# Seven block products instead of eight in three steps of the middle chunks of three projections

## The chip, the cores and the metric

The kernel runs on one core of one Trainium2 chip. The metric is device time in microseconds, the median of repeated executions. TensorE does the matmuls, ScalarE (ACT in the rows) and VectorE (DVE) prepare operands and take results out of the PSUM banks, GpSimd (POOL) and SyncE (SP) issue DMAs.

## The reference, cut to what matters

One block of 256 tokens and width 2048 passes two layers. In the first layer three projections stand in a row after the attention:

```
y_a = einsum('bsc,cd->bsd', sigmoid(o_a) * h_a * silu(z_a), w_a)
y_b = einsum('bsc,cd->bsd', o_b * silu(z_b), w_b)
y = sigmoid(g_a) * y_a + sigmoid(g_b) * y_b
return x + einsum('bsd,de->bse', y, w_out)
```

In the second layer `w_out_2` closes the mixing part, followed by a residual addition and the MLP:

```
y = concatenate([y_f, y_a], axis=-1)
h = h + einsum('bse,ed->bsd', y, w_out[layer])
```

w_b, w_out and w_out_2 are 2048 x 2048 in float32. The three multiply a [256, 2048] activation.

## The kernel before, in words

**Numbers in two halves.** Each float32 operand is split into a rounded part (`w_hi`, `a_hi`) and a remainder (`w_lo`, `a_lo`). A block product is three matmuls of 128 x 128 by 128 x 512: hi by hi, hi by lo, lo by hi.

**Weights.** All weights lie in DRAM as one stream of units of 1 MB, in the order of use. SP loads unit after unit into four places of `raw`. A unit is cut into pieces of two 512-column blocks (`WHERE`). For each piece, in `split`, ScalarE writes the rounded part into one of four places of `w_hi` once TensorE has left that place (`w_used`), VectorE then writes the remainder into `w_lo` (`w_rest`), and TensorE waits for that. Both engines run four pieces ahead of TensorE. `pieces(n, slot)` does n pieces, and after each of them the extra work that `slot(j)` names; TensorE has slots of the same numbers. Each engine works strictly in the order written.

**A chunk** is 512 output columns of a projection: `project` runs 8 pieces (16 tiles of the inner dimension), 12 matmuls each, for two token tiles into two of the four banks `proj`. A projection of 2048 columns is four chunks, which use the banks in turns. After a chunk VectorE reads the banks: in w_b it multiplies by the second gate and adds (`y * sigmoid(ga) + bank * sigmoid(gb)`), in w_out and w_out_2 `add_chunk` adds the residual. ScalarE makes the four gate sigmoids of a chunk in slot 6, into `stg` and `stg2`.

**Turning the activation.** The result of one projection is transposed on TensorE as the operand of the next: six groups in slots 1 to 6 of the last chunk (`turn_tail`), two in slots 2 and 3 of the next projection's first chunk (`turn_head`); ScalarE takes the rounded part and VectorE the remainder.

**Pairs.** Seven pairs of chunks in the input projection and the MLP's down projection run otherwise already. A pair is two chunks at once, in 8 steps of two inner tiles. A plain step has 8 block products in two pieces. A sum step (`sum_step`) forms the same with 7 products, from sums of weight blocks (`sum_weights`, on VectorE, put behind the remainder of the first piece of the unit before) and sums of activation blocks; its unit gives four pieces, of 2, 1, 2 and 2 products. Results lie in four banks `whole` and four banks `mixed`, so that a pair needs all eight banks; `join_mixed` and `join_whole` put them together on VectorE. In the input projection two of eight steps are sum steps; their activation sums (`sum_x`, rounded in `round_x_sums`) are formed once, chunks ahead, for all seven pairs.

Of the kernel before, what the change touches and what calls it, by code (L numbers as in the profile page):

```python
# [13 lines left out]
P = 128  # L14
TOK, TT = 256, 2
# [28 lines left out]

UNITS_IN = 1 + 4 * 6
# [14 lines left out]
SUMS_IN = 2 * PAIRS_IN  # L60

# [105 lines left out]
def build(nc, stream, x_in, consts_in, early_in, params_in, pos_in, dft_in, alibi_in, fg_in, wf_in, z_store, ga_store, gb_store,  # L167
# [6 lines left out]
    with ctx:  # L174
# [65 lines left out]
        m_lo = place("m_lo", [P, KT, TOK], f32r, 128)  # L240
        w_hi_end = place("w_hi_end", [P, RING, PIECE], f32r, 64)
# [31 lines left out]
        drain = {2: stg2[:, 1, :], 3: stg[:, 0, :], 0: stg2[:, 0, :], 1: stg[:, 1, :]}  # L273
        x_of["k1"] = x_of["k3"] = stg
# [69 lines left out]
        def w_sums(i):  # L344

            if i < 2 * 5:
                return w_sum_vo[:, i % 2, :]
            return (w_sum_z if i < SUMS_IN else w_sum)[:, i % 2, :]

# [147 lines left out]
        def _(pool):  # L497
# [57 lines left out]
            pool.wait_ge(gated, GATED_IN + 8)  # L555
# [6 lines left out]
            for q in range(PAIRS):  # L562
# [8 lines left out]
                for i, o in enumerate(END_ORDER):  # L571
                    pool.wait_ge(part_read, 5 * (PAIRS_IN + q) + 2 + i)
# [8 lines left out]
        def _(pe):  # L581
# [211 lines left out]
            def end_step(kt, whole, hi, lo):  # L793

                pe.wait_ge(w_rest, piece.at(2))
                for o in END_ORDER:
# [3 lines left out]
                    if o != END_ORDER[-1]:  # L800
# [170 lines left out]
            projection(b_head, b_before, y_tail)  # L971

            r_tail, r_head, r_before = turn(nat, lambda g: pe.wait_ge(res_ready, 2 * (g // 2 + 1)))
            projection(y_head, y_before, r_tail)
# [118 lines left out]
            projection(mix_slot, mix_before, m_tail)  # L1093
# [49 lines left out]
            def pair(q):  # L1143

                whole, mixed = parts[q % 2], parts[1 - q % 2]
                if q:
                    pe.wait_ge(part_read, 5 * (PAIRS_IN + q - 1) + 1)
                else:
                    pe.wait_ge(t_by_dve, by_dve.at())
                for step in range(STEPS):  # L1150
                    if q % 2 == 0:
                        pe.wait_ge(m_rest, up.at() - UP_CHUNKS + step + 1)
                    if step == SUM_AT[0]:
                        if q % 2 == 0:
                            pe.wait_ge(proj_read, chunk.at() * 2)
                        else:
                            pe.wait_ge(part_read, 5 * (PAIRS_IN + q))
# [10 lines left out]
            sums.add(len(GROUPS_IN))  # L1168
            for n in range(N_SLABS):
                for c in range(UP_CHUNKS):  # L1170
                    up.add()
                    if n and c < 2:
                        pe.wait_ge(part_read, 5 * (PAIRS_IN + 2 * n - 1) + (3, 5)[c])
# [7 lines left out]
                else:  # L1181
                    pe.wait_ge(part_read, 5 * (PAIRS_IN + PAIRS - 1) + 1)
# [7 lines left out]
        def _(act):  # L1190
# [352 lines left out]

            act.wait_ge(g_in[0], 16)
            act.wait_ge(g_in[1], 16)
            for c in range(4):
                def slot(j, c=c):
                    if c == 0:
                        turn_head(j)
# [1148 lines left out]
```

## Time and profile before

| | |
|---|---|
| median of 3 runs | 2102.2 us (2101.98 to 2102.29) |
| profiled execution | 2102.65 us, span 2100.8 us |
| TensorE busy (PE) | 2081.2 us, 99% of the span |
| VectorE busy (DVE) | 1451.9 us, 69% |
| ScalarE busy (ACT) | 1119.6 us, 53% |
| chain that ended last | PE 95%, DVE, DMA, ACT and issue 1% each |

The span is that of the profiled execution, from the first to the last instruction; its time holds a little around the span. Busy time counts the length of rows, which may overlap on TensorE.

### The profile page before, as it was taken

The numbers are of one execution on the slowest core, as the hardware profiler recorded it, in microseconds if no ns is written. First come the engines' busy times: TensorE is split into PE (matmuls) and PEld (weight loads), VectorE is DVE, ScalarE is ACT, GpSimd is POOL, SyncE is SP. The second block draws the span as 40 slices with busy tenths as digits, with TensorE's granted clock in tenths as the row PEclk, the third lists the DMA queues.
The fourth block names the chain that finished last, engine by engine and source line by source line (L and its number), as shares of the span: only waits on it lengthen the run. The fifth ranks groups of instructions, "written<-read, shape, count | busy, mean of one in ns | idle before, by whom it ended". The sixth has DMA issues, their size and how long they took to land.

```text
span 2100.8 us, 25106 instructions
## 1 busy us (share of the span) xinstructions
PE 2081.2 (99%) x10038; PEld 1749.1 (83%) x10038; DVE 1451.9 (69%) x1892; ACT 1119.6 (53%) x1465; POOL 69.2 (3%) x84
## 2 busy tenths in 40 slices
PE   8999999999999999999999999999999999999998
PEld 6888888888888888888888888888888888888886
DVE  5977788875555776556554455466896896797794
ACT  5455555555444675554444454454564565465463
POOL 0000000000000020000000000000010000000000
PEclk9999999999999999999999999999999999999999
DMA  7555555465465544365744542455476477567564
GB/s 273 180 190 193 199 193 208 182 243 195 175 219 198 189 154 168 127 234 199 297 180 181 184 177 101 160 201 180 177 236 229 170 231 240 180 215 255 183 212 132
DMA packets 61845, 411.80 MB, mean 196 GB/s; under 512 B 6816, under 2 KB 7200, under 8 KB 14624
## 3 DMA queue, kind: packets, MB, share of 16 engines
q1 hardware_dynamic: 53648, 380.61, 50.5%
q0 software_dynamic: 7648, 28.84, 4.9%
q8 instruction: 80, 1.31, 0.2%
q10 hardware_dynamic: 432, 0.73, 0.1%
q14 instruction: 37, 0.30, 0.0%
HBM read 392.59 MB, written 8.39 MB: 191 GB/s over the span
## 4 chain that ended last, share of the span: by engine, by line
PE 95%; DVE 1%; DMA 1%; ACT 1%; issue 1%; SPq 0%; POOLq 0%; POOL 0%; ACTq 0%; DVEq 0%
PE proj L637 15%; PE proj L639 15%; PE proj L638 15%; PE proj L1110 11%; PE proj L1114 6%; PE proj L750 4%; PE proj L752 4%; PE proj L751 4%; PE tbank L751 2%; PE tbank L750 2%; PE tbank L752 2%; PE tbank L596 2%; PE bank_a L750 1%; PE bank_a L752 1%; PE bank_a L751 1%; PE bank_b L752 1%
## 5 line engine op out<-in xcount | busy, mean ns | idle before, releaser
L1789 DVE TENSOR_TENSOR w_lo<-raw,w_hi 128x1024 fp32r<-128x1024 f32 x628 | 741.4, 1195 | 502.0 <-ACT w_hi L1221 494.8
L1221 ACT ACTIVATE w_hi<-raw 128x1024 fp32r<-128x1024 f32 x628 | 642.9, 1036 | 705.9 <-PE proj L639 466.0
L637 PE MATMUL proj<-w_hi,a_both 128*128 128x512 f32 x1280 | 513.3, 401 | 0.0
L639 PE MATMUL proj<-w_hi,a_both 128*128 128x512 f32 x1280 | 500.8, 391 | 0.0
L638 PE MATMUL proj<-w_lo,a_both 128*128 128x512 f32 x1280 | 499.4, 390 | 0.0
L639 PEld LDWEIGHTS proj<-w_hi,a_both 128*128 128x128 f32 x1280 | 240.7, 188 | 51.7
L638 PEld LDWEIGHTS proj<-w_lo,a_both 128*128 128x128 f32 x1280 | 241.3, 189 | 47.5
L637 PEld LDWEIGHTS proj<-w_hi,a_both 128*128 128x128 f32 x1280 | 241.1, 188 | 46.7
L1110 PE MATMUL proj<-a_both,w_hi 128*128 128x512 f32 x672 | 160.6, 391 | 0.3 <-DVE a_both L1835 0.3
L1110 PEld LDWEIGHTS proj<-a_both,w_hi 128*128 128x128 f32 x672 | 123.6, 188 | 24.4 <-DVE a_both L1835 0.5
L1789 DVE TENSOR_TENSOR w_lo_deep<-raw,w_hi_deep 128x1024 fp32r<-128x1024 f32 x86 | 98.3, 1164 | 47.6 <-ACT w_hi_deep L1221 47.4
L1221 ACT ACTIVATE w_hi_deep<-raw 128x1024 fp32r<-128x1024 f32 x86 | 84.3, 1011 | 76.0 <-PE proj L1114 55.6
L1114 PEld LDWEIGHTS proj<-a_both,w_lo 128*128 128x128 f32 x672 | 86.3, 191 | 3.3
L1114 PE MATMUL proj<-a_both,w_lo 128*128 128x256 f32 x672 | 87.3, 283 | 0.0
L1110 PE MATMUL proj<-a_both,w_hi_deep 128*128 128x512 f32 x352 | 84.1, 391 | 0.0
L1110 PEld LDWEIGHTS proj<-a_both,w_hi_deep 128*128 128x128 f32 x352 | 64.8, 188 | 12.5
L750 PE MATMUL proj<-w_hi,a_both 128*128 128x512 f32 x164 | 64.1, 391 | 0.1
L752 PE MATMUL proj<-w_hi,a_both 128*128 128x512 f32 x164 | 63.9, 389 | 0.0
L751 PE MATMUL proj<-w_lo,a_both 128*128 128x512 f32 x164 | 63.9, 389 | 0.0
L1114 PEld LDWEIGHTS proj<-a_both,w_lo_deep 128*128 128x128 f32 x352 | 45.3, 191 | 1.8
L1221 ACT ACTIVATE w_hi<-w_sum 128x1024 fp32r<-128x1024 f32 x38 | 38.8, 1056 | 15.0 <-PE proj L752 5.1
L1789 DVE TENSOR_TENSOR w_lo<-w_sum,w_hi 128x1024 fp32r<-128x1024 f32 x38 | 44.9, 1219 | 2.2 <-ACT w_hi L1221 2.2
(533 smaller groups left out, 3084.0 us busy)
## 6 DMA issues: line engine op xcount, KB each, us to landing
raw<-stream SPq DMA_DIRECT2D x358, 1024.0 KB, 4.8
nat<-stg POOLq DMA_DIRECT2D x35, 256.0 KB, 8.8
nat<-x SPq DMA_DIRECT2D x4, 512.0 KB, 9.8
z_store<-z POOLq DMA_DIRECT2D x1, 2048.0 KB, 8.2
ga_store<-z POOLq DMA_DIRECT2D x1, 2048.0 KB, 12.4
gb_store<-z POOLq DMA_DIRECT2D x4, 512.0 KB, 7.0
yb<-z_store POOLq DMA_DIRECT2D x4, 512.0 KB, 10.1
ga<-ga_store POOLq DMA_DIRECT2D x1, 2048.0 KB, 8.0
```

The costliest lines, as they stand in the source:

```text
L596: last = nc.tensor.transpose(tbank[(tr.n - aside.n) % 2][:, b * P:(b + 1) * P], src(b), ident)
L637: nc.tensor.matmul(banks[t][:, :], ah, wh, start=first, stop=False)
L638: nc.tensor.matmul(banks[t][:, :], ah, wl, start=False, stop=False)
L639: last = nc.tensor.matmul(banks[t][:, :], al, wh, start=False, stop=end)
L750: nc.tensor.matmul(bank[:, :], hi, wh, start=first, stop=False)
L751: nc.tensor.matmul(bank[:, :], hi, wl, start=False, stop=False)
L752: return nc.tensor.matmul(bank[:, :], lo, wh, start=False, stop=end)
L1110: nc.tensor.matmul(banks[f], hi_places[place_of(piece.n + i)][:, cols], a_both[:, kt, :, :].rearrange("p s t -> p (s t)"), start=(kt == 0) ...
L1114: last = nc.tensor.matmul(banks[f][:, 0:TOK], lo_places[place_of(piece.n)][:, cols], a_hi[:, kt, :], start=False, stop=(kt == KT - 1))
L1221: A(hi_places[s][:, 0:width], src, ACT.Copy).then_inc(w_rounded, 1)
L1789: V.tensor_tensor(lo_places[s][:, 0:width], src, hi_places[s][:, 0:width].bitcast(f32), SUB).then_inc(w_rest, 1)
```

## The change

w_b, w_out and w_out_2 keep their first and last chunk. The two middle chunks become a pair with sum steps at steps 1, 3 and 5 of 8 (`UNITS_MID` are the units at which the three pairs begin). The activation sums differ for each pair: `sums_mid` on VectorE and `round_mid` on ScalarE form three of them in slots 3 to 6 of the first chunk. TensorE's `pair_mid` waits, ahead of step 1, for the first chunk to have been read. Results are joined in `stg` and `stg2` in step 6, and each output is finished as TensorE ends it in step 7. In w_b the sigmoids overwrite `ga` and `gb`; those of the first chunk are made after slot 7's piece. POOL loads the tables for the second layer after the w_out pair instead of after w_b. The core of the diff (the rest are counters and the order of the stream):

```diff
+SUM_AT_MID = (1, 3, 5)
+UNITS_MID = (155, 171, 219)
+PAIRS_MID = len(UNITS_MID)
+MID_ORDER = (2, 0, 3, 1)
...
+    units += [f + i for f in UNITS_MID for i in SUM_AT_MID]
...
-            pool.wait_ge(gated, GATED_IN + 8)
+            pool.wait_ge(res_ready, 6)
...
-            def projection(head, before, tail):
+            def pair_mid(m):
+
+                whole, mixed = parts_in
+                pe.wait_ge(part_read, 5 * (PAIRS_IN + m))
+                pe.wait_ge(t_by_dve, by_dve.at())
+                for step in range(STEPS):
+                    if step == SUM_AT_MID[0]:
+                        pe.wait_ge(proj_read, chunk.at() * 2)
+                    if step in SUM_AT_MID:
+                        i = SUM_AT_MID.index(step)
+                        sum_step(2 * step, whole, mixed, a_hi, a_lo, mid_hi[i], mid_lo[i],
+                                 len(GROUPS_IN) + len(SUM_AT_MID) * m + i + 1, i == 0, i == len(SUM_AT_MID) - 1)
+                    elif step == STEPS - 1:
+                        end_step(2 * step, whole, a_hi, a_lo, MID_ORDER)
+                    else:
+                        plain_step(2 * step, whole, a_hi, a_lo, first=step == 0)
+                chunk.add(2)
+
+            def projection(m, head, before, tail):
 
                 project(a_hi, a_lo, slot=head, before=before)
-                project(a_hi, a_lo)
-                project(a_hi, a_lo)
-                project(a_hi, a_lo, slot=tail)
+                pair_mid(m)
+
+                def slot(j):
+                    if j == 1:
+                        pe.wait_ge(part_read, 5 * (PAIRS_IN + m) + 4)
+                    tail(j)
+                project(a_hi, a_lo, slot=slot)
...
+            def round_mid(m, j):
+
+                i = j - 3
+                if 0 <= i < len(SUM_AT_MID):
+                    act.wait_ge(ms_summed, len(GROUPS_IN) + len(SUM_AT_MID) * m + i + 1)
+                    A(mid_hi[i][:, :, :], mid_s[:, :, :], ACT.Copy).then_inc(ms_rounded, 1)
+
+            def pair_mid(m, inner):
+
+                for step in range(STEPS):
+                    def slot(j):
+                        inner(step, j)
+                        if step == SUM_AT_MID[-1] + 1 and j == 0:
+                            act.wait_ge(w_used, done.at(RING))
+                            if m == 0:
+                                act.wait_ge(gated, GATED_IN + 2)
+                            act.wait_ge(sumsq, sums.at())
+                            A(joined_mid[0], proj[0][:, :], ACT.Copy).then_inc(m_copied, 1)
+                    pieces(4 if step in SUM_AT_MID else 2, slot=slot)
+                chunk.add(2)
+
             act.wait_ge(g_in[0], 16)
             act.wait_ge(g_in[1], 16)
+            def gates(c, t):
+
+                for g in (ga, gb):
+                    y = g[:, t, c * CW:(c + 1) * CW]
+                    A(y, y, ACT.Sigmoid).then_inc(sig, 1)
+
+            def first_gates(j):
+                turn_head(j)
+                round_mid(0, j)
+                if j == 7:
+                    gates(0, 0)
+                    gates(0, 1)
+
+            def pair_gates(step, j):
+                plain = [s for s in range(STEPS) if s not in SUM_AT_MID]
+                if step in plain[:2] and j < 2:
+                    gates(1 + plain.index(step), j)
+
+            pieces(slot=first_gates)
+            chunk.add()
...
+            def sums_mid(m, j):
+
+                i, n = j - 3, len(SUM_AT_MID)
+                at = len(GROUPS_IN) + n * m
+                if 1 <= i <= n:
+                    dve.wait_ge(ms_rounded, at + i)
+                    V.tensor_tensor(mid_lo[i - 1][:, :, :], mid_s[:, :, :], mid_hi[i - 1][:, :, :].bitcast(f32),
+                                    SUB).then_inc(ms_rest, 1)
+                if 0 <= i < n:
+                    g = SUM_AT_MID[i]
+                    dve.wait_ge(ms_rest, at + i)
+                    chain(V.tensor_tensor(mid_whole.rearrange("p (a b) -> p a b", a=2),
+                                          a_hi[:, 2 * g:2 * g + 2, :].bitcast(f32),
+                                          a_lo[:, 2 * g:2 * g + 2, :].bitcast(f32), ADD))
+                    x = mid_whole.rearrange("p (b c) -> p b c", b=4)
+                    V.tensor_tensor(mid_s[:, 0, :], x[:, 0, :], x[:, 1, :], ADD)
+                    chain(V.tensor_tensor(mid_s[:, 1, :], x[:, 1, :], x[:, 3, :], SUB))
+                    chain(V.tensor_tensor(mid_s[:, 2, :], x[:, 3, :], mid_s[:, 0, :], SUB))
+                    V.tensor_tensor(mid_s[:, 3, :], x[:, 2, :], mid_s[:, 2, :], ADD).then_inc(ms_summed, 1)
+
+            def join_mid(m, part):
+
+                mixed, s = proj, joined_mid
+                if part == 0:
+                    dve.wait_ge(m_copied, PAIRS_IN + m + 1)
+                    chain(V.tensor_tensor(s[2], mixed[2][:, :], s[0], ADD))
+                    V.tensor_tensor(s[1], mixed[1][:, :], s[2], ADD).then_inc(dve_seq, 1)
+                    seq.add()
+                else:
+                    chain(V.tensor_tensor(s[2], mixed[3][:, :], s[2], ADD))
+                    V.tensor_tensor(s[3], mixed[1][:, :], s[2], ADD).then_inc(part_read, 1)
+                    dve.wait_ge(part_read, 5 * (PAIRS_IN + m) + 1)
+                    dve.sem_inc(proj_read, 4)
+
+            def whole_ready(m, i):
+
+                if i < 3:
+                    dve.wait_ge(part_done, 3 * (PAIRS_IN + m) + i + 1)
+                else:
+                    dve.wait_ge(w_used, done.at(RING + 2))
+
+            def pair_mid(m, inner, end):
+
+                for step in range(STEPS):
+                    def slot(j):
+                        inner(step, j)
+                        if step == SUM_AT_MID[-1] + 1:
+                            join_mid(m, j)
+                            if j == 1:
+                                inner(STEPS, 0)
+                    if step == STEPS - 1:
+                        end()
+                    pieces(4 if step in SUM_AT_MID else 2, slot=slot)
+                chunk.add(2)
+
+            def gate_a(c):
+
+                for t in range(TT):
+                    y = nat[:, t, c * CW:(c + 1) * CW]
+                    dve.wait_ge(sig, 8 + 8 + 4 * c + 2 * t + 2)
+                    V.tensor_tensor(y, y, ga[:, t, c * CW:(c + 1) * CW], MUL).then_inc(dve_seq, 1)
+                    seq.add()
+
+            def gate_b(c):
+
                 for t, b in enumerate(banks()):
-                    y = nat[:, t, c * CW:(c + 1) * CW]
-                    V.tensor_tensor(stg2[:, t, :], b[:, :], stg2[:, t, :], MUL).then_inc(proj_read, 1)
+                    cols = slice(c * CW, (c + 1) * CW)
+                    y = nat[:, t, cols]
+                    V.tensor_tensor(stg2[:, t, :], b[:, :], gb[:, t, cols], MUL).then_inc(proj_read, 1)
                     dve.wait_ge(proj_read, chunk.at(-1) * 2 + t + 1)
                     dve.wait_ge(dve_seq, seq.at())
                     V.tensor_tensor(y, y, stg2[:, t, :], ADD).then_inc(gated, 1)
+
+            def end_gates():
+
+                whole = parts_in[0]
+                dve.wait_ge(dve_seq, seq.at())
+                for i, o in enumerate(MID_ORDER):
+                    t, n = divmod(o, 2)
+                    cols = slice((1 + n) * CW, (2 + n) * CW)
+                    s, y = joined_mid[o], nat[:, t, cols]
+                    whole_ready(0, i)
+                    V.tensor_tensor(s, whole[o][:, :], s, SUB if o in (1, 2) else ADD).then_inc(part_read, 1)
+                    dve.wait_ge(part_read, 5 * PAIRS_IN + 2 + i)
+                    chain(V.tensor_tensor(s, s, gb[:, t, cols], MUL))
+                    V.tensor_tensor(y, y, s, ADD).then_inc(gated, 1)
+
+            def first_gates(j):
+                turn_head(j)
+                sums_mid(0, j)
+
+            def pair_gates(step, j):
+                plain = [s for s in range(STEPS) if s not in SUM_AT_MID]
+                if step == plain[1] and j == 1:
+                    gate_a(1)
+                if step == STEPS:
+                    gate_a(2)
+
+            def last_gates(j):
+                turn_tail(j)
+                if j == 7:
+                    gate_a(3)
+
+            pieces(slot=first_gates)
+            gate_a(0)
+            gate_b(0)
+            pair_mid(0, pair_gates, end_gates)
+            pieces(slot=last_gates)
+            gate_b(3)
...
+            def residual(m, other, head, g):
+
+                def first(j):
+                    head(j)
+                    sums_mid(m, j)
+
+                def inner(step, j):
+                    if step == STEPS:
+                        dve.wait_ge(dve_seq, seq.at())
+                        for o in MID_ORDER:
+                            t, n = divmod(o, 2)
+                            x, s = other[:, t, (1 + n) * CW:(2 + n) * CW], joined_mid[o]
+                            V.tensor_tensor(s, x, s, SUB if o in (1, 2) else ADD).then_inc(dve_seq, 1)
+                            seq.add()
+
+                def end():
+                    whole = parts_in[0]
+                    dve.wait_ge(dve_seq, seq.at())
+                    for i, o in enumerate(MID_ORDER):
+                        t, n = divmod(o, 2)
+                        whole_ready(m, i)
+                        V.tensor_tensor(nat[:, t, (1 + n) * CW:(2 + n) * CW], whole[o][:, :], joined_mid[o],
+                                        ADD).then_inc(part_read, 1)
+                        if i % 2:
+                            dve.wait_ge(part_read, 5 * (PAIRS_IN + m) + 2 + i)
+                            dve.sem_inc(res_ready, 2)
+                            res.add(2)
+                pieces(slot=first)
+                if m == 1:
                     dve.wait_ge(x_again, 16)
-                add_chunk(c, yb)
+                add_chunk(0, other)
+                pair_mid(m, inner, end)
+                pieces(slot=lambda j: turn_tail(j, g))
+                add_chunk(3, other)
+
+            residual(1, yb, turn_head, "mix_g")
```

## Rows read from the trace of the kernel before

**Rows 1.** The page: busy time of TensorE, and the chain that ended last.
```profile
PE 2081.2 (99%) x10038; PEld 1749.1 (83%) x10038; DVE 1451.9 (69%) x1892; ACT 1119.6 (53%) x1465; POOL 69.2 (3%) x84
...
PE 95%; DVE 1%; DMA 1%; ACT 1%; issue 1%; SPq 0%; POOLq 0%; POOL 0%; ACTq 0%; DVEq 0%
```

**Rows 2.** TensorE's timeline in w_out: start us, length us, engine, line, operation.
```profile
1026.92 0.39 PE L637 MATMUL proj<-w_hi,a_both 128*128 128x512 f32 x1
...
1048.68 0.39 PE L637 MATMUL proj<-w_hi,a_both 128*128 128x512 f32 x1
```

**Rows 3.** Timelines of ScalarE and VectorE, first chunk of w_out.
```profile
1015.76 1.06 ACT L1221 ACTIVATE w_hi<-raw 128x1024 fp32r<-128x1024 f32 x1 [1.60 <-PE proj L639]
...
1027.12 1.06 ACT L1221 ACTIVATE w_hi<-raw 128x1024 fp32r<-128x1024 f32 x1 [1.60 <-PE proj L639]
...
1016.86 1.23 DVE L1789 TENSOR_TENSOR w_lo<-raw,w_hi 128x1024 fp32r<-128x1024 f32 x1 [1.32 <-ACT w_hi L1221]
1018.00 0.68 DVE L1831 TENSOR_TENSOR a_both<-tbank,a_both 128x512 fp32r<-128x512 f32 x1
...
1028.21 1.23 DVE L1789 TENSOR_TENSOR w_lo<-raw,w_hi 128x1024 fp32r<-128x1024 f32 x1 [1.44 <-ACT w_hi L1221]
1029.35 1.52 DVE L2331 TENSOR_TENSOR nat<-proj,yb 128x512 f32<-128x512 f32 x2
```

**Rows 4.** Timelines of VectorE and ScalarE, activation sums of the input projection.
```profile
79.47 0.69 DVE L1985 TENSOR_TENSOR x_whole<-a_both 128x512 f32<-128x512 f32 x1
...
81.05 0.29 DVE L1991 TENSOR_TENSOR xs<-x_whole,xs 128x128 f32<-128x128 f32 x1
...
84.25 0.62 ACT L1310 ACTIVATE xs_hi<-xs 128x512 fp32r<-128x512 f32 x1
84.77 1.25 ACT L1301 ACTIVATE stg<-proj,inv 128x512 f32<-128x512 f32 x2
```

**Rows 5.** Timelines of VectorE and TensorE, a pair with sum steps 3 and 5.
```profile
220.09 1.22 DVE L1803 TENSOR_TENSOR w_sum_vo<-raw 128x1024 f32<-128x1024 f32 x1
...
222.67 2.96 DVE L1789 TENSOR_TENSOR w_lo<-raw,w_hi 128x1024 fp32r<-128x1024 f32 x3
...
223.49 0.39 PE L752 MATMUL proj<-w_hi,a_both 128*128 128x512 f32 x1
223.95 0.50 PE L750 MATMUL proj<-w_hi,a_both 128*128 128x512 f32 x1
224.28 0.39 PE L751 MATMUL proj<-w_lo,a_both 128*128 128x512 f32 x1
```

**Rows 6.** ScalarE's timeline in an early projection, with idle time before in brackets.
```profile
71.84 0.64 ACT L1297 ACTIVATE z<-stg 128x512 f32<-128x512 f32 x1 [1.53 <-DVE stg L1962]
72.38 1.04 ACT L1221 ACTIVATE w_hi<-raw 128x1024 fp32r<-128x1024 f32 x1
```

**Rows 7.** Timelines of ScalarE and VectorE, gates of w_b's first chunk.
```profile
934.63 1.28 ACT L1555 ACT_TABLE_LOAD   x1
...
938.02 2.03 ACT L1221 ACTIVATE w_hi<-raw 128x1024 fp32r<-128x1024 f32 x2
...
941.45 0.68 DVE L2322 TENSOR_TENSOR stg<-proj,stg 128x512 f32<-128x512 f32 x1
942.16 0.69 DVE L2325 TENSOR_TENSOR nat<-nat,stg 128x512 f32<-128x512 f32 x1
942.77 0.68 DVE L2322 TENSOR_TENSOR stg<-proj,stg 128x512 f32<-128x512 f32 x1
```

**Rows 8.** TensorE's timeline at the start, and the window (PEclk last but two).
```profile
10.76 1.97 PE L680 MATMUL proj<-cst,nat 128*128 128x128 f32 x8 [3.91 <-DMA nat<-x]
...
12.96 0.63 PE L638 MATMUL proj<-w_lo,a_both 128*128 128x512 f32 x1
...
15.52 0.50 PE L638 MATMUL proj<-w_lo,a_both 128*128 128x512 f32 x1
...
10.00:15.00 5.00, 4.24 (x14) 3.74 (x15) 5.00 (x10) 4.98 (x9) 0.00 (x0) 1.00 1.02 416
```

More of the change, by code:

```diff
@@ L240, in build @@
         m_lo = place("m_lo", [P, KT, TOK], f32r, 128)
+        w_sum_mid = place("w_sum_mid", [P, 2, 2 * PIECE], f32, 160.25)
+        mid_hi = [place(f"mid_hi{i}", [P, 4, P], f32r, 176.25 + 4 * i) for i in range(len(SUM_AT_MID))]
+        mid_lo = [place(f"mid_lo{i}", [P, 4, P], f32r, 178.25 + 4 * i) for i in range(len(SUM_AT_MID))]
         w_hi_end = place("w_hi_end", [P, RING, PIECE], f32r, 64)
@@ L791, in sum_step, with end_step @@
                 piece.add()
-            def end_step(kt, whole, hi, lo):
+            def end_step(kt, whole, hi, lo, order=END_ORDER):
                 pe.wait_ge(w_rest, piece.at(2))
-                for o in END_ORDER:
+                for o in order:
                     tok = slice(o // 2 * P, (o // 2 + 1) * P)
@@ L1563, in res_squares, with residual, last @@
                     square_sum(stg2[:, t, :], nat[:, t, c * CW:(c + 1) * CW], ss2[:, t, c:c + 1])
-            for c in range(4):
-                def slot(j, c=c):
-                    if c == 0:
-                        turn_head(j)
-                    if c == 3:
-                        turn_tail(j, "mix_g")
-                    if c and j == 3:
-                        res_squares(c - 1, 2 * c)
-                pieces(slot=slot)
+            def residual(m, head, g):
+                base = 8 * (m - 1)
+                def first(j):
+                    head(j)
+                    round_mid(m, j)
+                def inner(step, j):
+                    if step == 0 and j == 1:
+                        res_squares(0, base + 2)
+                def last(j):
+                    turn_tail(j, g)
+                    if j in (4, 5):
+                        res_squares(j - 3, base + 2 * (j - 2))
+                pieces(slot=first)
                 chunk.add()
+                pair_mid(m, inner)
+                pieces(slot=last)
+                chunk.add()
+            residual(1, turn_head, "mix_g")
             for i in range(4):
@@ L1653, in _ @@
                     mapped(g)
-            for c in range(4):
-                def slot(j, c=c):
-                    if c == 0:
-                        last_maps(j)
-                    if c == 3:
-                        turn_tail(j, "mlp_g")
-                    if c and j == 3:
-                        res_squares(c - 1, 8 + 2 * c)
-                pieces(slot=slot)
-                chunk.add()
+            residual(2, last_maps, "mlp_g")
             def round_hidden(c):
@@ L2425, in _ @@
                     mapped(g)
-            for c in range(4):
-                pieces(slot=last_maps if c == 0 else
-                       (lambda j: turn_tail(j, "mlp_g")) if c == 3 else None)
-                add_chunk(c, nat)
+            residual(2, nat, last_maps, "mlp_g")
             def rest_of_hidden(c):
```

90 lines of the change are left out of this document (42 added, 48 removed).

## The prediction

> **What bounds the kernel now.** I read the page first. Its busy table and its chain of work that ended last both name TensorE: 99% of the span busy, 95% of the chain [rows 1]. So time is won only by taking matmuls away, and lost wherever TensorE is made to wait. Next I read TensorE's timeline for the price of one matmul. A row is 0.39 us long, but consecutive rows overlap; from the first row of the second chunk of w_out to the 97th there are 21.76 us, 0.2267 a matmul [rows 2]. A weight piece of 12 matmuls is 2.72 us, a chunk of 8 pieces 21.76.
>
> Then the timelines of ScalarE and VectorE in the first chunk of w_out [rows 3], since each piece passes them (rounding, then the remainder) before TensorE may use it. The reader is to see the lead. With four places, the piece handled in slot j is used four pieces later, and ScalarE can start on it only when TensorE has left the piece of slot j. Three pieces of lead remain, 8.16 us, of which rounding and remainder take 1.10 + 1.23. A delay of up to 5.8 us is therefore free, and a longer one stops TensorE.
>
> **What is removed.** Each sum step has seven block products of three matmuls where it had eight. Nine sum steps (three pairs) remove 27 matmuls: 27 x 0.2267 = 6.1 us. The rows' length would make it 27 x 0.391 = 10.6. The Trainium skill (Perfetto Trace Analysis, Identifying the Most-Contended Engine) warns that matmul busy time misleads because matmuls are pipelined; the overlap in [rows 2] agrees, and 6.1 stands.
>
> **What is added in the first chunk.** I time everything from S, the start of ScalarE's rounding in slot 3 (1015.76 in w_out) [rows 3]. The chunk ends on TensorE at E = S + 11.16: the next one's first matmul starts at 1026.92 [rows 2]. Two things are due afterwards: the second piece of step 0 at E + 2.72, and step 1 at E + 5.44 = S + 16.60. Step 1 waits for VectorE to have read the first chunk out of its banks. Before, that read was due a whole chunk after E; VectorE does it at E + 2.4 to E + 4.0 [rows 3], so the new deadline leaves 1.4 us even without new work.
>
> The new work lies just ahead of it, in slots 3 to 6, and is a relay: VectorE forms a sum, ScalarE rounds it in the same slot, and only then takes the next weight piece, on which VectorE's next slot depends. Prices: rounding a piece until VectorE starts 1.10, its remainder 1.14 to the next start, the turned tile's remainder 0.60 [rows 3]; the sum 1.87 (79.47 to 81.34), its rounding 0.52 to the next start, its remainder 0.73 (a 512-column operation of 0.69 and the wait behind it) [rows 4]; the weight sums for step 1, in slot 4, 2.58 [rows 5]; hand-off 0.03.
>
> Slot 3: 1.10 + 1.14 + 0.60 + 1.87 + 0.03 + 0.52 = 5.26. Slot 4, with the remainder of the first sum and the weight sums: 1.10 + 1.14 + 2.58 + 0.73 + 1.87 + 0.03 + 0.52 = 7.97. Slot 5, without the weight sums: 5.39. ScalarE starts slot 6 at S + 18.62 and slot 7 at S + 19.6, which it now starts at S + 11.4 [rows 3]; this delay of eight is beyond the free 5.8. Slot 6 takes 1.10 + 1.14 + 0.60, slot 7 has a half piece of 0.60, so VectorE is through at S + 22.1. Reading the chunk takes 1.52 and a wait, 1.6 [rows 3]: S + 23.7 against the due S + 16.6, **7.1 us of stall in w_out**. (Some 1.8 of it is already spent at step 0's second piece, ready at S + 15.6 against S + 13.9.)
>
> That such a relay does hold ScalarE back is in the trace: in the early projections it waits 1.53 us for VectorE's convolution before it may take the next piece [rows 6]. There the delay stayed within the lead.
>
> w_out_2 is the same without the two turned tiles in slots 2 and 3: VectorE saves 0.60, TensorE some 0.5, so **7.0**.
>
> In w_b, with the same distances, the chunk isn't just added. VectorE multiplies by sigmoids that ScalarE now makes after slot 7: at S + 19.6 and a half piece, 0.6, so S + 20.2, it starts, and table load and four sigmoids take 3.39 [rows 7], so the last ends at S + 23.7. Then come one multiplication, 0.60, and 2.0 until the second bank is read [rows 7]: S + 26.3, **9.7 us**.
>
> **Inside and at the end of the pairs.** With sums at steps 3 and 5, a pair of the in-projection stalls in step 4, because VectorE's weight sums for step 5 stand ahead of the remainder of step 4's second piece: 0.46 and 0.33 between starts, 0.34 too much [rows 5]. Here steps 2 and 4 both lie so. After the long stall the ring is full, so I take 0.34 once in w_out and w_out_2; in w_b ScalarE's sigmoids and VectorE's first factor come on top in step 2 (1.2 each), and I take 1.4. Together 2.1.
>
> At the end of the w_b pair VectorE owes four outputs of three operations each (0.72 + 0.72 + 0.61, by [rows 7] with their waits), 8.2 us. Ahead of them, counted from the end of step 5, stand a remainder, two joins, the remainder of the piece whose place comes free at 5.44, two more joins and two first factors: they end at 10.6. The outputs end at 18.8, the remainder behind them is ready at 20.0. TensorE wants that piece at 16.3 (six pieces of 2.72): **3.7 us**. In the other two pairs the four outputs take one operation each and the piece comes just in time, 16.4: 0.1, counted as nothing.
>
> Sigmoids in place spare ScalarE a wait for the sums before; it had idle time there, so nothing. The bank waits at the pair's start, the later load of alibi and the Fourier tables (three transfers; their use is four chunks away, and behind them on the queue stand only two power requests that are asked for a chunk later) on POOL's queue and the reordered stream cost nothing: a unit's DMA is issued some five pieces, 14 us, before VectorE first reads it. If a landing took longer than that it would stall TensorE; I keep 2 us for it in the range.
>
> Sum: 9.7 + 7.1 + 7.0 + 2.1 + 3.7 = 29.6 lost, 6.1 won, +23.5.
>
> **The clock.** Three of the stalls leave TensorE idle for 5.3 to 8 us at a stretch. The only idle of that kind in this trace is at the start: after 3.91 us idle, matmuls start 0.43 apart (12.96 to 15.52, seven of them), the lower of the two levels, 1.2 GHz, though the granted clock's column says 1.00 for that window [rows 8]. That is 7 x 0.2 = 1.4 us lost. By the column it would be 0; a stretch at half speed as long as from 10.76 to 15.52 would cost 2.4. I take 1.1 each, since TensorE's slowness also shortens the stalls that follow: 3.3. The Trainium skill (TensorE: Matmul & The Clock Gate, HAM oscillation — how this bites in real kernels) says that waits between groups of matmuls bring the half rate back; by it all three pay, and no row here shows it in mid-kernel.
>
> The profiled execution took 2102.65 us around a span of 2100.8, 0.45 over the median. On the median: 2102.2 + 23.5 + 3.3 = **2129.0**.
>
> **Rivals.**
> *No clock loss*: the relay as above, granted clock full throughout: 2125.7. For it: the column of [rows 8]. Against: the starts in the same row group.
> *VectorE's own work alone counts*: ScalarE's turns somehow overlap. From S + 1.1 VectorE has four remainders 4.56, the tile 0.60, three sums 5.61, three remainders 1.8, weight sums 2.58, half piece 0.60, reading 1.6: S + 18.4, a stall of 1.8; 1.7 in w_out_2; in w_b S + 16.9 + 1.2 + 2.0 = S + 20.1, 3.5. With 2.1 and 3.7, 12.8 - 6.1: 2109. Against: each engine runs in order, and [rows 6] shows the wait.
> *All hidden, faster*: the sums are finished within the lead. Only the 0.34 twice a pair remain: 2102.2 - 6.1 + 2.0 = 2098. It needs S + 23.7 to be S + 16.6 or less in all three pairs. VectorE's list just given is already longer, and the late outputs of w_b would have to vanish too.
> *Worse*: the half rate lasts longer (2.4 each, four times) and a landing is late: 2125.7 + 9.6 + 2 = 2137.
>
> **Chances.** Forecast with clock loss 0.47, without 0.32, VectorE alone 0.10, worse 0.07, hidden 0.04. Range: from halfway to the VectorE rival to the worse case, 2116 to 2137; it leaves out about 0.17. A measurement tells about 0.2%, 4.2 us, from nothing. Faster by more than that 0.03 (the hidden case lies at its edge), within it 0.03 (the same case, and VectorE alone where w_b's end is also cheaper), slower 0.94.
>
> **What would show it.** In the profile after: in w_out and w_out_2 one idle stretch of TensorE of 4 to 6 us ahead of the first sum step, released by VectorE's read of the first chunk, and one of 1.5 to 2 us ahead of it, released by a weight remainder; in w_b 7 to 9 us; ScalarE idle for VectorE's sums three times in each first chunk, 3 to 5 us each; a weight remainder releasing TensorE 3 to 4 us late in w_b's last chunk; starts 0.43 apart after the stalls. The matmul rows of these projections fall by 27. The prediction is wrong if ScalarE's rounding of the next piece starts ahead of VectorE's sum, if step 1 follows step 0 without a gap, or if VectorE's sums take well under 1.87.

## The result and the profile after

| | before | after |
|---|---|---|
| median | 2102.09 us (2101.02 to 2102.29) | 2133.58 us (2133.10 to 2134.16) |
| span of the profiled execution | 2100.8 us | 2132.1 us |
| mean granted clock over the span | 0.999 | 0.994 |

The changed kernel is slower: ratio 1.0152, 95% interval 1.0139 to 1.0164. Predicted were 2129.0 us and a range of 2116 to 2137; the time is 4.6 us above the one and inside the other. Three of the experiments below (the late outputs, the earlier gates, the GpSimd multiplication) had one execution each of 3320 or 4260 us, which is left out of their figures.

The page of the kernel after, its busy line and the chain that ended last:

```profile
PE 2085.8 (98%) x10011; PEld 1747.6 (82%) x10011; DVE 1524.5 (72%) x2015; ACT 1139.1 (53%) x1495; POOL 69.2 (3%) x84
...
PE 92%; DVE 4%; ACT 2%; issue 1%; DMA 0%; SPq 0%; POOLq 0%; DVEq 0%; POOL 0%; ACTq 0%
```

Against [rows 1] TensorE has 27 matmuls fewer, as the change says, and is busy 4.6 us longer: rows at half the clock are longer. VectorE's share of the chain went from 1% to 4%. Where TensorE stood, the table of its waits tells (sum, times, longest; two waits for the first load, as long before within 0.3 us, and those under 2 us left out):

```profile
PE proj L768 <- DVEq L2506: 10.1, 2, 5.1
PE proj L768 <- DVE stg L2457: 7.8, 1, 7.8
PE bank_a L768 <- DVE w_lo L1871: 5.2, 4, 1.6
...
PE proj L655 <- DVE w_lo L1871: 3.3, 1, 3.3
```

L768 is the first matmul of a pair's block product. The first two lines are step 1 waiting for the read of the first chunk: 5.1 us each in w_out and w_out_2, 7.8 in w_b. The third is mostly the second piece of step 0, the fourth the last chunk of w_b. No such line stood in the table of before.

The first chunk of w_out on ScalarE; S is 1033.14, the row that answers to 1015.76 in [rows 3]:

```profile
1033.14 1.06 ACT L1261 ACTIVATE w_hi<-raw 128x1024 fp32r<-128x1024 f32 x1 [1.60 <-PE proj L657]
...
1037.87 0.63 ACT L1589 ACTIVATE mid_hi<-stg 128x512 fp32r<-128x512 f32 x1 [3.19 <-DVE stg L2407]
1038.41 1.04 ACT L1261 ACTIVATE w_hi<-raw 128x1024 fp32r<-128x1024 f32 x1
1045.84 0.63 ACT L1589 ACTIVATE mid_hi<-stg 128x512 fp32r<-128x512 f32 x1 [6.38 <-DVE stg L2407]
1046.37 1.04 ACT L1261 ACTIVATE w_hi<-raw 128x1024 fp32r<-128x1024 f32 x1
1051.22 0.63 ACT L1589 ACTIVATE mid_hi<-stg 128x512 fp32r<-128x512 f32 x1 [3.80 <-DVE stg L2407]
1051.75 1.56 ACT L1261 ACTIVATE w_hi<-raw 128x1024 fp32r<-128x1024 f32 x2
```

Three times ScalarE stands before `mid_hi` until VectorE has the sum, and takes the next weight piece only then. VectorE's rows between the first and the second show the other half of the relay:

```profile
1039.48 1.22 DVE L1871 TENSOR_TENSOR w_lo<-raw,w_hi 128x1024 fp32r<-128x1024 f32 x1 [1.65 <-ACT w_hi L1261]
1040.62 1.22 DVE L1885 TENSOR_TENSOR w_sum_mid<-raw 128x1024 f32<-128x1024 f32 x1
...
1043.21 0.69 DVE L2395 TENSOR_TENSOR mid_lo<-stg,mid_hi 128x512 fp32r<-128x512 f32 x1
1043.93 0.69 DVE L2400 TENSOR_TENSOR stg<-a_both 128x512 f32<-128x512 f32 x1
...
1055.17 1.52 DVE L2503 TENSOR_TENSOR nat<-proj,yb 128x512 f32<-128x512 f32 x2
```

It waits 1.65 for that piece, forms the weight sums, the first sum's remainder and only then the second sum; the chunk is read last. TensorE's timeline at that place, and at the start of w_b's last chunk:

```profile
1051.36 0.39 PE L770 MATMUL tbank<-w_hi,a_both 128*128 128x512 f32 x1
1056.80 0.69 PE L768 MATMUL proj<-w_hi,a_both 128*128 128x512 f32 x1 [5.06 <-DVEq L2506]
1057.29 0.63 PE L769 MATMUL proj<-w_lo,a_both 128*128 128x512 f32 x1
...
1060.28 0.43 PE L770 MATMUL bank_b<-w_hi,mid_lo 128*128 128x512 f32 x1
1060.55 0.40 PE L768 MATMUL proj<-w_hi,mid_hi 128*128 128x512 f32 x1
```
```profile
1000.06 0.80 PE L655 MATMUL proj<-w_hi,a_both 128*128 128x512 f32 x1 [3.33 <-DVE w_lo L1871]
...
1004.92 0.63 PE L657 MATMUL proj<-w_hi,a_both 128*128 128x512 f32 x1
1005.35 0.80 PE L614 MATMUL tbank<-cst,nat 128*128 128x128 f32 x4
```

After each stop starts are 0.43 us apart instead of 0.2267 [rows 2]. Windows laid on those starts alone give the granted clock (the last column but two):

```profile
951.50:954.60 3.10, 3.10 (x8) 2.45 (x9) 2.91 (x3) 1.34 (x4) 0.00 (x0) 0.51 0.00 0
1000.10:1005.30 5.20, 5.20 (x12) 3.99 (x13) 3.91 (x4) 0.00 (x0) 0.00 (x0) 0.50 0.58 203
1056.90:1060.40 3.50, 3.50 (x9) 2.72 (x10) 2.30 (x2) 1.95 (x5) 0.00 (x0) 0.51 0.65 269
1374.00:1377.80 3.80, 3.80 (x9) 3.00 (x10) 2.26 (x2) 2.15 (x5) 0.00 (x0) 0.50 0.58 241
```

Four stretches at the lower level, 1.2 GHz. There column and starts agree, unlike in [rows 8]: the record of the granted clock in that trace begins only at 15.74 us, behind the window shown there.

### The profile page after: what moved, and what is told of

It is laid out like the page before. It is cut to its first block, busy times and chain, and to the rows that moved or that the text cites. A ratio compares the mean times of both kernels' runs of the same rounds, so it can differ in the third digit from the quotient of the medians.

```text
span 2132.1 us, 25242 instructions
## 1 busy us (share of the span) xinstructions
PE 2085.8 (98%) x10011; PEld 1747.6 (82%) x10011; DVE 1524.5 (72%) x2015; ACT 1139.1 (53%) x1495; POOL 69.2 (3%) x84
## 4 chain that ended last, share of the span: by engine, by line
PE 92%; DVE 4%; ACT 2%; issue 1%; DMA 0%; SPq 0%; POOLq 0%; DVEq 0%; POOL 0%; ACTq 0%
PE proj L655 13%; PE proj L657 12%; PE proj L656 12%; PE proj L1150 11%; PE proj L1154 6%; PE proj L768 4%; PE proj L770 4%; PE proj L769 4%; PE tbank L770 3%; PE tbank L768 3%; PE tbank L769 3%; PE tbank L614 2%; PE bank_a L768 2%; PE bank_a L770 2%; PE bank_a L769 2%
## 5 line engine op out<-in xcount | busy, mean ns | idle before, releaser
L1871 DVE TENSOR_TENSOR w_lo<-raw,w_hi 128x1024 fp32r<-128x1024 f32 x628 | 734.0, 1187 | 447.7 <-ACT w_hi L1261 440.2
L655 PE MATMUL proj<-w_hi,a_both 128*128 128x512 f32 x1088 | 439.2, 404 | 3.3 <-DVE w_lo L1871 3.3
L657 PE MATMUL proj<-w_hi,a_both 128*128 128x512 f32 x1088 | 426.6, 392 | 0.0
L656 PE MATMUL proj<-w_lo,a_both 128*128 128x512 f32 x1088 | 425.2, 391 | 0.0
L657 PEld LDWEIGHTS proj<-w_hi,a_both 128*128 128x128 f32 x1088 | 205.1, 188 | 44.7
L655 PEld LDWEIGHTS proj<-w_hi,a_both 128*128 128x128 f32 x1088 | 205.5, 189 | 43.1 <-DVE w_lo L1871 3.6
L656 PEld LDWEIGHTS proj<-w_lo,a_both 128*128 128x128 f32 x1088 | 205.7, 189 | 40.2
L768 PE MATMUL proj<-w_hi,a_both 128*128 128x512 f32 x173 | 68.6, 397 | 18.0 <-DVEq L2506 10.1
L770 PE MATMUL proj<-w_hi,a_both 128*128 128x512 f32 x173 | 68.0, 393 | 0.0
L769 PE MATMUL proj<-w_lo,a_both 128*128 128x512 f32 x173 | 68.0, 393 | 0.0
L768 PE MATMUL tbank<-w_hi,a_both 128*128 128x512 f32 x173 | 67.3, 389 | 0.0
L769 PE MATMUL tbank<-w_lo,a_both 128*128 128x512 f32 x173 | 67.3, 389 | 0.0
L770 PE MATMUL tbank<-w_hi,a_both 128*128 128x512 f32 x173 | 67.3, 389 | 0.0
```

What stands on the lines that cost most here:

```text
L655: nc.tensor.matmul(banks[t][:, :], ah, wh, start=first, stop=False)
L656: nc.tensor.matmul(banks[t][:, :], ah, wl, start=False, stop=False)
L657: last = nc.tensor.matmul(banks[t][:, :], al, wh, start=False, stop=end)
L768: nc.tensor.matmul(bank[:, :], hi, wh, start=first, stop=False)
L769: nc.tensor.matmul(bank[:, :], hi, wl, start=False, stop=False)
L770: return nc.tensor.matmul(bank[:, :], lo, wh, start=False, stop=end)
```

## The experiments

All are made from the changed kernel. Each group was compared with the kernel before on its own chip, where that took 2101.7 (first four), 2101.3 (next three) and 2101.5 us (last two). The changed kernel was set against 2102.09, so a difference between it and a run holds some 0.4 to 0.8 us of chip and noise.

### Is it the relay, or VectorE's work?

ScalarE rounds a sum one slot later, and so takes the next weight piece first. No work is taken away.

```diff
             def round_mid(m, j):
-                i = j - 3
+                i = j - 4
```

> The changed kernel, but ScalarE rounds each activation sum one slot later, after the next weight piece; VectorE does the same work in the same slots. Theory (the relay in slots 3 to 5 makes the stalls): ScalarE no longer waits for a sum with a weight piece behind it; only VectorE's own work remains, a stall of about 1.8 us in w_out, 1.7 in w_out_2, 3.5 in w_b, and no slow clock behind the first two. The three first-chunk stalls of 1.7 + 7.9, 1.7 + 5.2 and 1.6 + 5.2 us with 5 us of slow clock fall to about 7: near 2112 us. Rival (VectorE's added work, not the order, sets the stalls): unchanged, 2133. Rival (the bank wait ahead of step 1 costs this much whatever stands in the first chunk): unchanged, 2133.

Measured: 2115.13 us (2114.97 to 2115.7), ratio 1.0065 (1.005 to 1.008): 18.5 us less than the changed kernel. TensorE at step 1 of w_out in this run:

```profile
1043.47 0.39 PE L770 MATMUL tbank<-w_hi,a_both 128*128 128x512 f32 x1
1045.58 0.50 PE L768 MATMUL proj<-w_hi,a_both 128*128 128x512 f32 x1 [1.72 <-DVEq L2506]
1045.91 0.40 PE L769 MATMUL proj<-w_lo,a_both 128*128 128x512 f32 x1
```

The stop fell from 5.06 to 1.72 us, and after it starts are at full rate. Set against the kernel before on its own chip each time, the gain is 18.1. So the order of two instructions on ScalarE, not the amount of work, made most of the stall. What is left of it in w_out (1.72) is near the 1.8 that the rival of VectorE's own work gave. The run missed its expectation because w_b kept a wait of 5.2 us, where 3.5 had been foretold, and nine starts 0.43 apart behind it: there VectorE still stands 1.35 us before the first factor until ScalarE's sigmoids are done.

### Spread over six slots

Sums in slots 1, 3 and 5, each one's rounding and remainder a slot later.

```diff
             def round_mid(m, j):
-                i = j - 3
+                i, odd = divmod(j - 2, 2)
-                if 0 <= i < len(SUM_AT_MID):
+                if not odd and 0 <= i < len(SUM_AT_MID):
...
```

> The changed kernel with the sums in slots 1, 3 and 5 of the first chunk and rounding and remainder in slots 2, 4 and 6. The work is the same, nothing is left out. Theory: VectorE's delay never passes the lead, so the stall ahead of step 1 goes to about 0 in w_out and w_out_2 and to about 1.4 us in w_b, where the sigmoids still come after slot 7; the end of the w_b pair stays (3.3 us and slow clock, about 6 together), and the small stalls inside the pairs stay. Sum 2102.1 - 6.1 + 1.4 + 1.4 + 0.7 + 5.9 = about 2105.5 us. Rival (VectorE has too much to do in the first chunk): it stays above 2112. Rival (the pairs as such cost TensorE more than 6 us): 2112 or more as well, with the idle time inside the pairs.

Measured: 2109.99 us (2108.11 to 2110.92), ratio 1.0038 (1.0023 to 1.0052). The waits of step 1 in w_out and w_out_2 are gone; the miss of 4.5 us is in what was too small to see before. VectorE in the third step of w_out's pair, then TensorE's row that waits for it:

```profile
1045.80 1.22 DVE L1885 TENSOR_TENSOR w_sum_mid<-raw 128x1024 f32<-128x1024 f32 x1
...
1048.40 2.96 DVE L1871 TENSOR_TENSOR w_lo<-raw,w_hi 128x1024 fp32r<-128x1024 f32 x3
```
```profile
1049.67 0.50 PE L768 MATMUL bank_a<-w_hi,a_both 128*128 128x512 f32 x1 [0.71 <-DVE w_lo L1871]
```

The weight sums of the next sum step (2.6 us) stand ahead of the remainder that TensorE needs first. The starts are 1.10 us apart there instead of 0.23, and 0.47 two steps on. In the prediction this was 0.34 once a pair. Besides, w_b keeps 2.6 us at step 1.

### What the clock alone takes

TensorE gets 87 matmuls whose results nothing reads, in the stretches where it would stand (32, 21 and 21 ahead of the three steps 1, 13 in w_b's last chunk). Nothing else is changed, but for a wait until the banks that they write are free.

```diff
+                        idle_work([proj[2 * (chunk.n % 2) + t] for t in range(TT)], (32, 21, 21)[m])
                         pe.wait_ge(proj_read, chunk.at() * 2)
...
```

> The changed kernel plus 87 matmuls whose results nobody reads, placed where TensorE sits idle: 32, 21 and 21 ahead of step 1 of the three pairs, 13 ahead of the third piece of the last chunk of w_b. They fill 7.3, 4.8, 4.8 and 2.9 us of idle time of 7.9, 5.2, 5.2 and 3.3. Theory (idle stretches bring the lower clock, for seven to twelve matmuls afterwards, 1.5 + 1.6 + 1.9 + 2.6 us): the matmuls after them start 0.23 us apart instead of 0.43, and the time falls by about 7.5, to 2126 us, with more work done. Rival (the slow starts are the ramp of the sequence itself, or the idle time alone is the whole loss): no change, 2133, or more if the added matmuls delay something.

Measured: 2126.2 us (2125.88 to 2126.36), ratio 1.0117 (1.0102 to 1.0132). With more work on the busiest engine the kernel takes 7.4 us less (7.0 with each set against the kernel before on its own chip). A window on the matmuls behind the stop of w_b's last chunk:

```profile
997.60:1000.30 2.70, 2.70 (x12) 2.23 (x13) 2.70 (x3) 0.00 (x0) 0.00 (x0) 1.00 0.41 55
```

The granted clock is 1.00, and the twelve matmuls take 2.86 us from the first start to the next group's (997.51 to 1000.37), where they take 5.29 in the changed kernel. So some 7 us of the loss are the lower clock after the stops, and the rest of it, some 24, is the stops themselves less the products won.

### The late outputs of w_b

The four outputs are no longer finished in a row ahead of the last two remainders; two come before them, one between, one after.

```diff
-                    if step == STEPS - 1:
-                        end()
+                    if step == STEPS - 1 and m == 0:
+                        end(range(2))
+                        pieces(2, slot=lambda j: end(range(2 + j, 3 + j)))
...
```

> The changed kernel with one thing moved: at the end of the w_b pair VectorE does two of its four outputs, then the remainder of the next weight piece, then the third output, the next remainder and the fourth output. Theory (the last chunk's third piece is late because its remainder stands behind all twelve operations): the idle stretch of 3.3 us and the 2.6 us of slow clock behind it go, all but 0.5: near 2128 us. Rival (the piece is late by its place in the ring, or TensorE waits for the outputs themselves before it may turn them): no change, 2133.

Measured: 2129.7 us (2129.23 to 2130.5), ratio 1.0134 (1.0117 to 1.0151), 3.9 us less (3.4 between the profiled spans). The wait of 3.3 and its slow starts are gone (5.9 us together), but the transposes of the last chunk now wait for the outputs and their remainders:

```profile
PE tbank L614 <- DVE a_both L1913: 1.0, 1, 1.0
...
PE tbank L614 <- DVE stg L2476: 0.3, 1, 0.3
```

These 1.3 us are the new wait, the one that the rival named. Another 1.7 us went into the clock: behind the three stops that are left 9, 12 and 11 starts are slow, where the changed kernel has 7, 8 and 9 (6.8 us in place of 5.1).

### Weight sums behind the second piece

The spread kernel, with the weight sums of these pairs put behind the remainder of the unit's second piece instead of its first.

```diff
-                    if u + 1 in SUM_UNITS and piece.n == FIRST_PIECE[u]:
+                    late = SUMS_IN <= (SUM_UNITS.index(u + 1) if u + 1 in SUM_UNITS else -1) < SUMS_IN + SUMS_MID
+                    if u + 1 in SUM_UNITS and piece.n == FIRST_PIECE[u] + late:
```

> The kernel of e2_spread, with the weight sums for a sum step put behind the remainder of the second piece of the unit before it instead of the first, for the three pairs alone. Theory: inside the pairs the plain steps wait because these sums (2.58 us) stand ahead of their second piece's remainder; in e2_spread that is 0.9 to 1.1 us of gaps and 0.2 to 0.4 us more in a pair. They go: about 3.5 us less than e2_spread, near 2106.5. Rival (VectorE has too little time in steps 1 to 5, whatever the order): the gaps move to the next sum step's first piece, and the time stays at 2110.

Measured: 2106.77 us (2104.21 to 2107.59), ratio 1.0023 (1.0014 to 1.0032), as expected. Two waits are left of the change, both in w_b:

```profile
PE proj L655 <- DVE w_lo L1871: 3.3, 1, 3.3
PE proj L768 <- DVE stg L2459: 3.2, 1, 3.2
```

### Earlier gates in w_b

The same, the sigmoids of w_b moved into slots 0, 1, 3 and 5 and step 0, the first factor into slot 6, the outputs placed as in the run above.

```diff
-                if j == 7:
-                    gates(0, 0)
-                    gates(0, 1)
+                if j in (0, 1, 3, 5):
+                    gates(j // 2 - j // 5 if j > 1 else 0, {0: 0, 1: 1, 3: 0, 5: 1}[j])
...
```

> The kernel of e5_weight_sums_after, with w_b's sigmoids made in slots 0, 1, 3 and 5 of the first chunk and in step 0, VectorE's first factor in slot 6 and step 0, and the outputs at the end of the w_b pair in two halves as in e4_outputs_later. The same work as the changed kernel. Theory: the wait of 2.6 us ahead of step 1 of w_b with its slow clock (1.7), and most of 3.3 + 2.6 at its end go; what is left against the kernel before is the 6.1 us won less 1 to 2 us of gaps: near 2097.5, ratio 0.998. Rival (the pair of w_b can't be had without a loss of that size, since VectorE's twelve operations must stand somewhere): 2102 or more.

Measured: 2102.6 us (2100.05 to 2103.68), ratio 1.0004 (0.9994 to 1.0013), the rival's time and not the 2097.5 of the theory. The end of the pair is cured but for the 1.3 us of the transposes, its start is not: 3.0 us remain at step 1, followed by 14 starts 0.43 apart (6.14 us, 3.0 more than at full rate). VectorE ahead of that stop:

```profile
933.80 1.22 DVE L1884 TENSOR_TENSOR w_sum_mid<-raw 128x1024 f32<-128x1024 f32 x1
...
936.39 0.68 DVE L2400 TENSOR_TENSOR stg<-a_both 128x512 f32<-128x512 f32 x1
...
943.04 0.68 DVE L2461 TENSOR_TENSOR stg<-proj,gb 128x512 f32<-128x512 f32 x1
```

The sigmoids are no longer late, VectorE is: from 922 to 944 us it has hardly a gap, and the read of the chunk ends at 943.72, behind weight sums, third sum and both factors.

### A multiplication given to GpSimd

The same, with six of the first factors (`y * sigmoid(ga)`) on GpSimd, which computes nothing there.

```diff
+            for i in range(6):
+                c, t = divmod(i, 2)
+                y = nat[:, t, c * CW:(c + 1) * CW]
+                pool.wait_ge(sig, 8 + 8 + 4 * c + 2 * t + 2)
+                nc.gpsimd.tensor_tensor(y, y, ga[:, t, c * CW:(c + 1) * CW], MUL).then_inc(a_gated, 1)
...
```

> The kernel of e6_gates_early, with the six multiplications by the first gate on GpSimd instead of VectorE. Theory (VectorE is what is short around the w_b pair): another 0.5 to 1.5 us less than e6, near 2096.5. Rival (GpSimd and VectorE slow each other down in SBUF, or GpSimd is too slow to be done in time): the same as e6 or more.

Measured: 2103.2 us (2101.95 to 2104.53), ratio 1.0009 (1.0 to 1.0018), no gain; the wait at step 1 grew to 5.1 us. GpSimd's timeline and VectorE's:

```profile
924.07 1.53 POOL L574 TENSOR_TENSOR nat<-nat,ga 128x512 f32<-128x512 f32 x1 [0.70 <-ACT gb L1618]
...
936.43 1.29 POOL L574 TENSOR_TENSOR nat<-nat,ga 128x512 f32<-128x512 f32 x1 [4.47 <-ACT gb L1618]
```
```profile
924.38 1.77 DVE L2406 TENSOR_TENSOR stg<-a_both 128x512 f32<-128x512 f32 x1
...
936.49 2.32 DVE L1890 TENSOR_TENSOR w_sum_mid<-raw 128x1024 f32<-128x1024 f32 x1
```

The two VectorE rows take 0.68 and 1.22 us in the run with earlier gates. They lie beside GpSimd's and are longer by 1.09 and 1.10, more than the 0.64 us that one factor cost VectorE. The Trainium skill (GPSIMD Engine Reference, Specifications) says that GpSimd shares its SBUF interfaces with VectorE, and that they contend with VectorE's instructions that have two SBUF inputs. Both rows have two, and this trace agrees.

### Pairs in w_out and w_out_2 only

The kernel with the later weight sums, w_b as four plain chunks; its sigmoids stay in place.

```diff
-UNITS_MID = (155, 171, 219)
+UNITS_MID = (171, 219)
...
```

> Pairs in w_out and w_out_2 alone, with the sums spread over the slots and the weight sums behind the second piece's remainder as in the run before the gates were moved; w_b is four plain chunks again, its sigmoids still in place. If the relay between ScalarE and VectorE and the placing of the weight sums were all that cost these two pairs anything, they keep 18 of the 27 products: 2102.1 less 18 x 0.2267 = 4.1, so 2098.0, with no wait of TensorE of over 0.5 us in w_b, w_out or w_out_2 and no starts 0.43 us apart. Rival: a pair costs something that no wait shows (the transposes and the tail with four chunks' work behind them), and it stays at 2101 to 2102.

Measured: 2098.28 us (2097.13 to 2099.45), ratio 0.9984 (0.9975 to 0.9993): 3.2 us faster than before, 0.16%, and the only kernel here that beats it. The table of TensorE's waits has no line of the three projections left:

```profile
PE tbank L698 <- DMA nat<-x: 5.3, 1, 5.3
PE proj L698 <- DMA nat<-x: 3.1, 1, 3.1
PE tbank L614 <- ACT x_q L1573: 1.5, 2, 1.4
PE proj L655 <- DVE v_b L2368: 0.3, 1, 0.3
PE proj L1156 <- DVE a_both L1910: 0.3, 1, 0.3
```

The 18 products are worth 4.1; 3.2 are seen, and the interval (1.5 to 5.3 us) holds both.

### The first chunk read by ScalarE

The kernel with earlier gates and three pairs; ScalarE copies w_b's first chunk out of its banks, and VectorE gates it in the third step of the pair.

```diff
             pieces(slot=first_gates)
+            for t, b in enumerate(banks()):
+                A(stg2[:, t, :], b[:, :], ACT.Copy).then_inc(proj_read, 1)
...
```

> The kernel with the early gates and all three pairs, with w_b's first chunk copied out of its two accumulators by ScalarE (two copies behind its last rounding) and its gating moved to the third step of the pair. In the run with early gates VectorE read that chunk at 941.72 to 943.72 us, behind a third sum that began at 936.39 because the weight sums (933.80 to 936.4) stood before it, and TensorE stood still from 940.6 to 943.8 and then ran 14 starts 0.43 us apart. If the late read is the whole cause, that wait of 3.0 and the 2.9 us of slow starts go: 2102.8 - 5.9 = 2097, the transposes' 1.3 at the end left. Rival: the copies only push ScalarE's rounding of the weight sums behind, VectorE's remainder of them ends at about 945 all the same, and the wait moves to the second step's weights: 2101 to 2103.

Measured: 2101.49 us (2100.76 to 2103.68), ratio 1.0001 (0.9992 to 1.001). The 3.0 us at step 1 and the slow starts are gone, so the late read was their cause. The time is the rival's, but the wait came out where neither had it:

```profile
PE bank_a L768 <- DVE w_lo L1870: 2.4, 2, 2.1
```

TensorE now waits 2.1 us in the pair, for a remainder behind the moved gating. None of the places tried here for the gating of w_b is free of such a wait, and three pairs end at the time of before.

## Why the prediction was right, and where a size was off

**The relay.** Right to within 0.04 us: ScalarE's next roundings were foretold for S + 5.26, 13.23 and 18.62, and start at S + 5.27, 13.23 and 18.61 (its waits for the sums are 3.2, 6.4 and 3.8 us, where 3 to 5 had been named). Step 1 was foretold for S + 23.7 and starts at S + 23.66. The reordering on ScalarE alone took 18.5 us off.

**First-chunk stalls.** From the gaps between starts, less 0.23 each: w_out 1.71 + 5.21 = 6.9 (7.1 predicted), w_out_2 1.60 + 5.22 = 6.8 (7.0), w_b 1.72 + 7.94 = 9.7 (9.7). The 1.7 at step 0's second piece had been foretold as 1.8.

**Inside and end of the pairs.** Between starts about 2.0 against 2.1 inside (1.3 in w_b, 0.35 in each of the others), 3.4 against 3.7 at w_b's end. That one 0.34 a pair was enough held only while the long stall had filled the ring: without it the same place cost 1.1 + 0.47 between starts (spread kernel). As terms of this change they were sized right.

**Products won.** 27 matmuls fewer. 6.1 us stands in the sum below, and the two-pair kernel bears it out as far as it goes.

**The clock: the step that was too small.** The prediction said that three stalls bring the lower level back, at 1.1 us each, and gave 3.3. Measured from the starts it is 1.5 in w_b (seven intervals, 951.47 to 954.60: 3.13 - 1.59), 1.7 in w_out, 1.9 in w_out_2, and 2.6 in a fourth place that the sum had left out, w_b's last chunk (1000.06 to 1005.35: 5.29 - 12 x 0.2267). Together 7.7; the run without the idle time gives 7.0 to 7.4 by another way. The reduction from 1.4 to 1.1 for shortened later stalls was unfounded: with the slow starts gone (unread matmuls) the stall inside w_b's pair, the one of note behind them, is 1.10 us between starts in place of 1.06. The 3.3 us wait had been predicted, but not counted as a stop that slows the clock.

The row that the term came from was also misread. The prediction took the start of the kernel before as a fall of the clock after 3.91 us idle [rows 8]. The first transposes, ahead of that idle time, are just as slow: they start 0.22 us apart, as the eight at 10.76 do, and 0.11 apart only later:

```profile
4.91 1.94 PE L680 MATMUL tbank<-cst,nat 128*128 128x128 f32 x8 [4.91 <-DMA nat<-x]
...
16.78 0.49 PE L680 MATMUL bank_a<-cst,nat 128*128 128x128 f32 x3
```

So TensorE ran slowly from its first row, and [rows 8] show no stop that brings the lower level back. That the stops in mid-kernel do was right all the same; it is shown by the windows above and the run with unread matmuls.

Sum with the measured sizes: 23.4 + 2.0 + 3.4 - 6.1 + 7.7 = 30.4, against 31.3 us between the spans and 31.5 between the medians. Of the missing 0.9, 0.2 is the first load; the rest is unassigned. Without the clock the spans leave 23.6, and 23.5 was foretold. In that closeness is some luck: the terms foretold were 0.8 too large in all, and about as much is unassigned.

**The rivals.** *No clock loss* (2125.7) falls: windows at 0.50, and it is what the run with unread matmuls shows, 2126.2. *VectorE's work alone* (2109) falls for the change as it is. Its stall of 1.8 in w_out is what is left once ScalarE's order is changed, 1.72; the spread kernel's 2110 is near its time by other terms. *Worse* (2137) had the four slow stretches right in number, at 2.4 each instead of 1.9, and no landing was late. *All hidden* (2098) falls with the stalls; only with two pairs and another order was that time reached. The lower end of the range, said to lie halfway to the VectorE rival, would be 2117 from 2125.7 or 2119 from 2129.0, and not 2116.

**On the clock's rule.** The Trainium skill (TensorE: Matmul & The Clock Gate, HAM oscillation — how this bites in real kernels) says that waits between groups of matmuls bring the half rate back, each time anew. This trace agrees, four times of four after waits of 3.3 to 7.8 us, and so do the experiments, after 2.6 (spread) and 3.0 us (earlier gates) too; after 1.7 us (sums rounded a slot later) and 2.1 us (chunk read by ScalarE) it stayed away.

## What to carry to other kernels

When two in-order engines hand each other work within one slot, put the answer one slot after the question. In w_out that alone cut the stop from 5.06 to 1.72 us, and with the questions spread over six slots it was gone; within one slot the prefetch of the whole ring stands behind the hand-off. Price a stop of the busiest engine by its length and the clock after it, for every stop in the sum, also the ones in small terms. And try a change in each of its places by itself: here two of three pay, and the third, where VectorE is full, takes back at least what the two win.

## What the hardware showed that was not expected

- A shorter stop can be followed by more slow starts: in the changed kernel 7 intervals after 7.8 us (1.5 us lost) and 12 after 3.3 (2.6 us lost). But the length of the stop does not settle the number: the same wait of 3.3 us is followed by 7 in the run with sums rounded a slot later, and with the late outputs moved the 7.7 us of w_b are followed by 9 and the 5.1 of w_out by 12. The windows on the idle time ahead of the starts at 951.47 and 1000.06 show what differs, which is when the granted clock fell:

```profile
944.00:947.60 3.60, 0.00 (x0) 0.00 (x0) 2.43 (x3) 3.57 (x5) 0.00 (x0) 1.00 0.22 91
947.80:951.40 3.60, 0.00 (x0) 0.00 (x0) 3.22 (x5) 3.60 (x6) 0.00 (x0) 0.50 0.92 291
997.00:998.80 1.80, 0.00 (x0) 0.00 (x0) 1.73 (x4) 0.86 (x2) 0.00 (x0) 1.00 0.00 0
999.00:1000.00 1.00, 0.00 (x0) 0.00 (x0) 1.00 (x2) 0.00 (x0) 0.00 (x0) 0.50 0.00 0
```

  In the long stop over 3.6 us at the lower level pass while TensorE has nothing to do and cost nothing; in the short one it is about 1 us, and more of the slow stretch falls on matmuls. Why the level falls just then, no run here tells.
- Giving TensorE 87 more matmuls made the kernel some 7 us faster.
- A GpSimd multiplication of 1.3 to 1.5 us lengthened VectorE rows beside it by up to 1.1 us.
